# Block products for part of both 2048-row output projections

**Trace summary.** One profiled execution on the slowest core, in us unless ns is written; L12 is line 12 of the kernel. 1 busy time (PEld: TensorE's weight loads), 2 busy tenths in 40 slices (PEclk: granted clock), 3 DMA queues, 4 the chain that ended last, 5 costly groups with the idle time before them and its releaser, 6 DMA issues.

```text
span 1303.0 us, 17714 instructions
## 1 busy us (share of the span) xinstructions
PE 1293.0 (99%) x6826; PEld 1093.0 (84%) x6826; DVE 826.7 (63%) x1200; ACT 586.1 (45%) x976; POOL 454.0 (35%) x208
## 2 busy tenths in 40 slices
PE   9999999999999999999999999999999999999998
PEld 7888888888778888888888787898879999998886
DVE  7999728233292466665434575567989999985442
ACT  5224323222333466656633345568464444443223
POOL 2444544444444442452544342323430000015441
PEclk9999999999999999999999999999999999999999
DMA  4333423333723422226143345433323223323331
GB/s 163 97 97 105 128 83 97 97 97 97 274 81 97 129 65 82 82 64 212 49 161 97 114 146 153 125 104 124 96 67 130 98 99 113 114 83 112 113 95 67
DMA packets 47870, 143.60 MB, mean 110 GB/s; under 512 B 6032, under 2 KB 6032, under 8 KB 47024
## 3 DMA queue, kind: packets, MB, share of 16 engines
q1 hardware_dynamic: 43984, 129.88, 32.0%
q10 hardware_dynamic: 3808, 12.64, 2.7%
HBM read 121.46 MB, written 10.49 MB: 101 GB/s over the span
## 4 chain that ended last, share of the span: by engine, by line
PE 95%; ACT 1%; DVE 1%; issue 1%; DMA 1%; POOL 0%; SPq 0%; POOLq 0%; ACTq 0%
PE bank L1867 30%; PE bank L1869 30%; PE bank L1868 30%; PE bank L2039 2%; PE bank L2028 1%; PE bank L2029 1%; DMA x<-x_in 1%; PE bank L1891 0%; POOL w_lo L624 0%; DVE zv L1600 0%; ACT f_prob_t L871 0%; PE bank L2354 0%; PE bank L2184 0%; PE bank L2185 0%; ACT pool_xg L718 0%
## 5 line engine op out<-in xcount | busy, mean ns | idle before, releaser
L624 POOL TENSOR_TENSOR w_lo<-raw,w_hi 128x1024 fp32r<-128x1024 f32 (+1 forms) x146 | 359.7, 2467 | 543.9 <-ACT w_hi L692 543.7
L692 ACT ACTIVATE w_hi<-raw 128x1024 fp32r<-128x1024 f32 x149 | 156.2, 1054 | 233.7 <-PE bank L1869 183.3
L669 POOL TENSOR_TENSOR w_lo<-raw,w_hi 128x1024 fp32r<-128x1024 f32 x22 | 53.5, 2437 | 263.3 <-DVE w_lo L1724 204.7
L1867 PE MATMUL bank<-y_hi,w_hi 128*128 128x512 f32 x256 | 101.5, 396 | 0.0
L1868 PE MATMUL bank<-y_lo,w_hi 128*128 128x512 f32 x256 | 101.3, 396 | 0.0
L1869 PE MATMUL bank<-y_hi,w_lo 128*128 128x512 f32 x256 | 101.2, 395 | 0.0
L1867 PE MATMUL bank<-pool_xg,w_hi 128*128 128x512 f32 x248 | 98.5, 397 | 0.2 <-POOL w_lo L624 0.2
L1868 PE MATMUL bank<-pool_xg,w_hi 128*128 128x512 f32 x248 | 98.1, 396 | 0.0
L1869 PE MATMUL bank<-pool_xg,w_lo 128*128 128x512 f32 x248 | 98.1, 395 | 0.0
L1867 PE MATMUL bank<-right,w_hi 128*128 128x256 f32 x336 | 94.4, 281 | 0.0
L1869 PE MATMUL bank<-right,w_lo 128*128 128x256 f32 x336 | 94.1, 280 | 0.0
(11 more groups left out here) (410 smaller groups left out, 3549.0 us busy)
## 6 DMA issues: line engine op xcount, KB each, us to landing
raw<-stream SPq DMA_DIRECT2D x187, 512.0 KB, 3.6
raw_x<-stream SPq DMA_DIRECT2D x18, 512.0 KB, 4.7
spill<-x ACTq DMA_DIRECT2D x2, 2048.0 KB, 6.8
xg_spill<-mla_xg ACTq DMA_DIRECT2D x2, 2048.0 KB, 11.9
rope_q<-turned_hl SPq DMA_DIRECT2D x64, 64.0 KB, 2.5
zx<-xg_spill SPq DMA_DIRECT2D x2, 1536.0 KB, 8.6
stacked<-fq SPq DMA_DIRECT2D x24, 128.0 KB
stacked<-fk SPq DMA_DIRECT2D x24, 128.0 KB
```

Source lines behind the costliest of these rows:

```text
L624: pool.tensor_tensor(w_lo[:, j % RING, 0:width], raw[:, j % RAW, 0:width], plain(w_hi[:, j % RING, 0:width]), ALU.subtract).then_inc(tile_ ...
L669: pool.tensor_tensor(w_lo[:, s, 0:D], raw[:, d % RAW, 0:D], plain(w_hi[:, s, 0:D]), ALU.subtract).then_inc(tile_lo, 1)
L692: act.activation(w_hi[:, t % RING, 0:width], raw[:, t % RAW, 0:width], ACT.Copy).then_inc(tile_hi, 1)
L1867: pe.matmul(target, a_hi, b_hi, start=start, stop=False)
```

**Timings so far.**

- median of 3 runs: 1304.52 us (1303.99 to 1305.34)
- the profiled execution: 1304.71 us, span 1303.0 us
- TensorE busy: 1293.0 us, 99% of the span
- VectorE, ScalarE, GpSimd busy: 826.7, 586.1, 454.0 us
- chain that ended last: TensorE 95%
- granted TensorE clock: full in all but the last slice
- load of a weight tile (512 KB), issue to landing: 3.6 us median

**Computes.**

```python
# pool_layer:  y = mixed * silu(z)          (512 x 2048)
return x + y @ w_out                        # w_out: 2048 x 1024
# mla_layer:   y = o.reshape(B, S, 2048) * silu(z)
return x + y @ w_out                        # w_out: 2048 x 1024
# after each: rmsnorm over the 1024 columns of x, then the next projection
```

**Change tried.** The inner dimension of both projections is cut in halves of eight blocks. The first half of all eight chunks is computed as before (one tile each), and so is the second half of chunks 6 and 7. The second half of chunks 0 to 5 is computed in three pairs. Each pair is a 2 x 2 block product: two halves of the inner dimension, two output chunks, two halves of the tokens, computed with seven block products in place of eight. Each product is 4 inner blocks x 3 matmuls of 256 columns. They need four sums of blocks of y (t1 to t4), made once for each projection, and four sums of blocks of weights for each pair (from its "direct" and "crossed" tile); VectorE makes all of these and their low parts, ScalarE their high parts. ScalarE copies the first product out of its bank, negated; VectorE combines the seven with x. The tiles are in the order of OUT_TILES. The raw slots of a pair are reloaded only when its weight sums are made.

```diff
+T_ORDER = (0, 1, 3, 2)
...
+OUT_TILES = (*(("first", m) for m in range(5)), ("direct", 0), ("crossed", 0), ("first", 5), ("direct", 1), ("crossed", 1),
+             ("first", 6), ("direct", 2), ("crossed", 2), ("second", 6), ("first", 7), ("second", 7))
+OUT_AT = {tile: i for i, tile in enumerate(OUT_TILES)}
+OUT_PAIRS = 3
+FIRST_BANK = (0, 1, 2, 3, 4, 1, 6, 7)
+CELL_BANKS = ((5, 6, 7, 0), (2, 3, 4, 5), (0, 1, 5, 2))
+OUT_SIGNALS, OUT_CUTS = 5, 6
+OUT_SUMS = 3
+HALF_K = PC // 2
+
+
+def out_blocks(kind, i):
+
+    if kind in ("first", "second"):
+        return [(k + HALF_K * (kind == "second"), i) for k in range(HALF_K)]
+    rows = (2, 3) if kind == "direct" else (3, 2)
+    return [(4 * r + c, 2 * i + n) for n, r in enumerate(rows) for c in range(4)]
+
+
+def out_pair(stage, i):
+
+    return OUT_PAIRS * (stage == "mla_out") + i
...
+            def out_loads(stage):
+
+                for j in range(7, len(OUT_TILES) - 1):
+                    kind, i = OUT_TILES[j - RAW]
+                    if kind in ("direct", "crossed"):
+                        sp.wait_ge(out_summed, OUT_SUMMED + OUT_SUMS * (out_pair(stage, i) + 1))
+                    load(0, TILE[stage] + j)
...
+            def out_stage(stage, n, gained, square, first=0):
+
+                def weight_casts(i):
+                    p = out_pair(stage, i)
+                    act.wait_ge(out_summed, OUT_SUMMED + OUT_SUMS * (p + 1))
+                    act.wait_ge(out_product_done, PRODUCT_DONE + OUT_SIGNALS * p)
+                    for r in range(2):
+                        act.activation(out_w_hi[:, r, :], out_sums[:, r, :], ACT.Copy).then_inc(out_cast, 1)
+
+                def copy_first(i):
+                    if i:
+                        act.wait_ge(n.x_ready, 2 * i)
+                    p = out_pair(stage, i)
+                    act.wait_ge(out_product_done, PRODUCT_DONE + OUT_SIGNALS * p + 1)
+                    act.activation(out_parts[:, 0, :], cells(stage, i)[0][:, TOKENS[0]], ACT.Copy, scale=-1.0).then_inc(first_copied, 1)
+
+                if first == 0:
+                    split_tile(stage, 0, 0)
+                done = 4 * (stage == "mla_out")
+                for i, t in enumerate(T_ORDER):
+                    act.wait_ge(t_summed, T_SUMMED + done + i + 1)
+                    act.activation(out_t_hi[:, t], out_t[:, t], ACT.Copy).then_inc(t_cast, 1)
+                for k in range(1, PC):
                     split_tile(stage, 0, k)
-                    if k >= 3 and k % 2:
-                        norm_chunk((k - 3) // 2)
-                norm_chunk(DC - 1)
+                    if k in (5, 8, 11):
+                        copy_first((k - 5) // 3)
+                    if k in (3, 7, 10):
+                        weight_casts((3, 7, 10).index(k))
+                    if k in (7, 10):
+                        first_chunk = 2 * (k == 10)
+                        square(first_chunk)
+                        square(first_chunk + 1)
+                    if k == 13:
+                        act.wait_ge(out_product_done, PRODUCT_DONE + OUT_SIGNALS * out_pair(stage, OUT_PAIRS))
+                        for c in range(4):
+                            gained(c)
+                        for c in (4, 5):
+                            gained(c)
+                            square(c)
+                    if k == 14:
+                        gained(6)
+                        square(6)
+                gained(DC - 1)
+                square(DC - 1)
...
+            def right_operands(stage, ready, y_count):
+
+                done, cuts = 4 * (stage == "mla_out"), OUT_CUTS * (stage == "mla_out")
+                b11, b12, b21, b22 = (block_of(z, 2 + r, half) for r in range(2) for half in range(2))
+                t1, t2, t3, t4 = (out_t[:, i] for i in range(4))
+                dve.wait_ge(ready, PC)
+                dve.tensor_tensor(t1, b12, b11, ALU.subtract).then_inc(t_summed, 1)
+                dve.wait_ge(t_summed, T_SUMMED + done + 1)
+                dve.tensor_tensor(t2, b22, t1, ALU.subtract).then_inc(t_summed, 1)
+                dve.wait_ge(t_summed, T_SUMMED + done + 2)
+                dve.tensor_tensor(t4, b21, t2, ALU.subtract).then_inc(t_summed, 1)
+                dve.tensor_tensor(t3, b12, b22, ALU.subtract).then_inc(t_summed, 1)
+                dve.wait_ge(t_summed, T_SUMMED + done + 4)
+                dve.wait_ge(y_hi_done, y_count)
+
+                def y_block_low(r):
+                    c = slice(4 * r, 4 * (r + 1))
+                    dve.tensor_tensor(y_lo[:, c, :], z[:, c, :], plain(y_hi[:, c, :]), ALU.subtract).then_inc(t_cut, 1)
+
+                def t_block_low(i):
+                    dve.wait_ge(t_cast, T_CAST + done + T_ORDER.index(i) + 1)
+                    dve.tensor_tensor(out_t_lo[:, i], out_t[:, i], plain(out_t_hi[:, i]), ALU.subtract).then_inc(t_cut, 1)
+
+                y_block_low(2)
+                t_block_low(3)
+                y_block_low(3)
+                t_block_low(1)
+                t_block_low(2)
+                t_block_low(0)
+
+            def residual(stage, n, xg_hi, xg_lo, gain, pairs):
+
+                def take(m):
+                    dve.wait_ge(tile_used, TILE[stage] + OUT_AT["first", m] + 1)
+                    dve.tensor_tensor(x[:, m, :], out_bank(stage, FIRST_BANK[m])[:], x[:, m, :], ALU.add).then_inc(bank_taken, 1)
+
+                def take_last(m):
+                    dve.wait_ge(tile_used, TILE[stage] + OUT_AT["second", m] + 1)
+                    dve.tensor_tensor(x[:, m, :], out_bank(stage, FIRST_BANK[m])[:], x[:, m, :], ALU.add).then_inc(n.x_ready, 1)
+
+                def weight_sums(i):
+                    p, t = out_pair(stage, i), TILE[stage] + OUT_AT["direct", i]
+                    for u in (t, t + 1):
+                        dve.wait_ge(tile_loaded[u % RAW], 16 * (u // RAW + 1))
+                    dve.wait_ge(out_cut, OUT_CUT + 2 * p)
+                    direct, crossed = raw[:, t % RAW, 0:D], raw[:, (t + 1) % RAW, 0:D]
+                    dve.tensor_tensor(halves(out_sums[:, 1, :]), halves(direct), both(crossed[:, HALF_D:D]), ALU.add).then_inc(out_summed, 1)
+                    dve.wait_ge(out_summed, OUT_SUMMED + OUT_SUMS * p + 1)
+                    dve.tensor_tensor(out_sums[:, 0, HALF_D:D], out_sums[:, 1, HALF_D:D], direct[:, 0:HALF_D], ALU.add).then_inc(out_summed, 1)
+                    dve.wait_ge(out_summed, OUT_SUMMED + OUT_SUMS * p + 2)
+                    dve.tensor_tensor(out_sums[:, 0, 0:HALF_D], out_sums[:, 0, HALF_D:D], crossed[:, 0:HALF_D], ALU.add).then_inc(out_summed, 1)
+
+                def weight_lows(i):
+                    p = out_pair(stage, i)
+                    for r in range(2):
+                        dve.wait_ge(out_cast, OUT_CAST + 2 * p + r + 1)
+                        dve.tensor_tensor(out_w_lo[:, r, :], out_sums[:, r, :], plain(out_w_hi[:, r, :]), ALU.subtract).then_inc(out_cut, 1)
+
+                def combine(i):
+                    p, m = out_pair(stage, i), 2 * i
+                    c, a, b, d = cells(stage, i)
+                    u4, u2, u3 = (out_parts[:, j, :] for j in range(1, 4))
+                    product = PRODUCT_DONE + OUT_SIGNALS * p
+                    dve.wait_ge(bank_taken, BANK_TAKEN + 2 * out_pair(stage, 0) + m + 2)
+                    dve.wait_ge(first_copied, FIRST_COPIED + p + 1)
+                    dve.wait_ge(out_product_done, product + 2)
+                    settle(dve.tensor_tensor(u2, c[:, TOKENS[1]], out_parts[:, 0, :], ALU.add))
+                    dve.wait_ge(out_product_done, product + 3)
+                    settle(dve.tensor_tensor(x[:, m, :], b[:], x[:, m, :], ALU.add))
+                    dve.wait_ge(out_product_done, product + 4)
+                    settle(dve.tensor_tensor(u3, d[:, TOKENS[0]], u2, ALU.add))
+                    settle(dve.tensor_tensor(halves(x[:, m + 1, :]), halves(x[:, m + 1, :]), both(u3), ALU.add))
+                    dve.wait_ge(out_product_done, product + 5)
+                    settle(dve.tensor_tensor(u4, a[:, TOKENS[1]], u2, ALU.add))
+                    dve.tensor_tensor(halves(x[:, m, :]), halves(x[:, m, :]), out_parts[:, 0:2, :], ALU.subtract).then_inc(n.x_ready, 1)
+                    dve.tensor_tensor(x[:, m + 1, :], a[:], x[:, m + 1, :], ALU.add).then_inc(n.x_ready, 1)
+
+                def low(k):
+                    low_chunk(n, k, xg_hi, xg_lo, gain)
+
+                def total(k):
+                    sum_chunk(n, k, pairs)
+
+                weight_sums(0)
+                for m in range(3):
+                    take(m)
+                weight_lows(0)
+                take(3)
+                take(4)
+                weight_sums(1)
+                combine(0)
+                weight_lows(1)
+                total(0)
+                total(1)
+                take(5)
+                weight_sums(2)
+                combine(1)
+                weight_lows(2)
+                total(2)
+                total(3)
```

(152 more changed lines are left out.)

16 lines of the change are left out of this document (7 added, 9 removed).

**Outcome.** New time over old: 1.0059, so slower.

The changed kernel takes 1312.3 us (median, 1311.75 to 1312.85), the kernel before 1304.8 us: ratio 1.0059, 95% interval 1.0048 to 1.0069. It is slower by 7.5 us, clear of the noise. The profiled execution has a span of 1310.6 us, against 1303.0.

What follows compares the result with a forecast made beforehand. The prediction took the kernel as bound in both projections by the number and pace of TensorE's matmuls. From 1304.5 us it took off 7.2 us saved and added 4 us of waits: 1301.3 us, range 1296.5 to 1310.

Steps and rivals of the forecast that it cites:

- The saving: TensorE, each projection: 144 wide matmuls out (33.3 us), 252 narrow ones in (29.7 us), 3.6 us less, 7.2 us in all.
- the 4 us for waits: TensorE waiting in the second projection: some 3 us at the fourth product, about 1 us over the other pairs.
- VectorE stretched by GpSimd: VectorE's SBUF operations beside GpSimd's low parts: 1.46 us on average, 2.26 us for the norm's sums, from 0.69.
- the raw slots held for the sums: Weight sums, 2.8 us a pair on VectorE, must be done before raw slots reload with the next two tiles (3.6 us).
- the copy behind a split: ScalarE copies a pair's first product only behind the split of the second of the next two tiles.
- the second projection as the worse one: TensorE reaches the first pair 20 us after y's last chunk there, against 28 us after its start in the first projection.
- The first pair of the second projection, 3 us: TensorE was expected to wait some 3 us there, at the fourth product.
- All other pairs, 1 us: TensorE was expected to wait about 1 us over all pairs but the first of the second projection.
- The way named for the other side: VectorE yields for each whole low part; sums 7 us later; waits 3 and 10 us; 1310 us. Chance of slower: 0.27.

**Why the prediction was wrong.**

The forecast was 1301.3 us, from 7.2 us saved on TensorE less 4 us of waits, in a range of 1296.5 to 1310 us. The kernel took 1312.3 us, against 1304.8 before.

**The main cause.** While GpSimd subtracts two tensors in SBUF to make the low part of a weight tile, VectorE's own operations on two tensors in SBUF stand still: 1024 columns took 3.43 us in place of 1.21, 2048 took 4.49 in place of 2.29, both 2.2 us more beside a subtraction of 2.40 us. The change gave VectorE a sequence of such operations that TensorE waits for, and tied the reload of the only two raw slots to its end. TensorE lost 14.2 us to waits in the two projections (4.4 and 9.9 us), twice what the products save. With GpSimd's subtraction replaced by fills that kept it about as long (two of 0.94 us and 16 columns of the subtraction), all waits went and the kernel took 1297.5 us, with the slots held as before. With the collisions left in but the sums made from data that was there, and no slot held, it took 1302.3 us, and 4.6 of the 14.2 us stayed. So the holding alone cost nothing, the collisions alone 4.6 us, and both together 14.2: VectorE halted, and a sequence with no slack behind it.

**The saving was right.** It was put at 144 wide matmuls less 252 narrow ones for each projection, 33.3 - 29.7 = 3.6 us. The projections shrank from 89.65 to 85.95 us and from 84.17 to 80.4 us once nothing waited, 3.7 and 3.8 us.

**The step that failed is the 4 us for waits.** The forecast named VectorE stretched by GpSimd, the raw slots held for the sums, the copy behind a split, and the second projection as the worse one, and all of that is there. The sum had some 3 us of waiting at the first pair of the second projection and about 1 us at all other pairs, 4 us in all; the two projections lost 14.2 us.

- **The first pair of the second projection, 3 us:** TensorE was idle there for 3.4 us (2.1 at its start, 1.25 at the fourth product). The size was near, in part by luck, since no working stood behind it. The stretch had been taken as an average (1.46 us in place of 0.69 on 512 columns). VectorE's y and t blocks took 20.6 us and 14.0 us when GpSimd made 16 columns only, so they were 6.6 us late. TensorE comes to the first pair about 22 us after y is complete, where the forecast had 20.
- **All other pairs, 1 us:** this is the term that was far off. TensorE was idle for 8.1 us at the other five pairs, 3.1 in the first projection and 5.0 in the second. Each pair's sums free the slots for the next pair's tiles: sums, load (3.6 us), split, low part, load, sums. That loop took 15.6 and 17.7 us in the second projection, and TensorE needs 15.5 us for a pair and the tile beside it. So the lateness of the first pair was never made up, and each new collision came on top: the three pairs there cost 3.4, 3.3 and 1.7 us.
- **The place:** the forecast saw one place to wait, the fourth product. There is a second at the start of each pair, where TensorE needs a bank that VectorE empties, and for the second and third pairs VectorE had queued that behind the next sums, which at the second pair waited for a load (5.5 us). These starts cost 6.1 us (2.1 and 4.0), the fourth products 5.3 us, as the profile counts them; the rest of the 14.2 us is short delays and matmuls that don't overlap across a gap.

**The way named for the other side was the one taken.** It had VectorE halted for the whole of each low part, the sums 7 us later, waits of 3 and 10 us, and 1310 us. Measured were y and t blocks that ended 6.6 us later, waits of 4.4 and 9.9 us, and 1312.3 us. It was priced as the edge of the range, but the rows ahead of the forecast already spoke for a halt of most of a GpSimd operation of 2.4 us: the norm's sums stood at 2.26 us on average, and the longest low part of y at 2.48 us, both in place of 0.69.

**It isn't the order of the queues.** With the copy moved ahead of the split on ScalarE the waits at the fourth product went, and most came back at the starts of pairs: 8.9 us idle in place of 11.5. A granted clock of 0.62 and 0.63 in two stretches of 4.5 us then cost 3.2 us: 1312.9 us. With the combination moved ahead of the next sums on VectorE the kernel took 1330.5 us, since the sums came 2.7 us and then 7.1 us later and the loads hang on them.

The Trainium skill, GPSIMD Engine Reference, section Key points, has GpSimd share its SBUF interfaces with VectorE, with contention when VectorE has two SBUF inputs. The traces agree with that rule: an addition with one operand in PSUM kept 0.68 us beside a GpSimd subtraction (at 288.65 us), one with both in SBUF went from 0.69 to 2.77 us.

What stays open: how much of the 9.9 us a third raw slot in the unshortened kernel would save; it wasn't tried, and neither was the same change with the low parts on another engine. Nor is it parted how much of the 14.2 us goes back to the wait for the loads and how much to the late release of the slots.

**What to carry to other kernels.**

When work is moved to an idle engine, price it by what it takes beside its neighbours, not alone, and take the worst row, not the mean, where the next engine waits for a sequence of such operations. Where an operation holds a buffer of a short ring, follow the loop once around (release, load, split, use) and compare it with the time the consumer takes for the same tiles: with 15.6 us against 15.5 us every delay is kept, and any reordering that makes the holder wait for the consumer closes the loop. A saving of 3.7 us in 84 us is gone with two waits of 2 us.

**What the runs showed of the hardware.**

- A fill on GpSimd doesn't disturb VectorE, a subtraction of as many columns does: beside two fills of 0.94 us each VectorE's 1024 columns took 1.21 to 1.24 us, beside the subtraction up to 3.43 us.
- It works the other way too: in the kernel with fills GpSimd's subtraction of 16 columns, 0.22 us when alone, took 1.61 us at 658.93 us. It ended at 660.54, just behind a VectorE operation on two tensors in SBUF that ran from 658.18 to 660.46 and kept its 2.28 us. The one that began first ran on, the other stood still. In the changed kernel the full subtraction took up to 3.22 us beside VectorE (at 252.92 us), against 2.40.
- A wait costs more than its length when TensorE's clock falls. With the combination moved up, after a wait of 5.2 us that ended at 288.29 us, the granted clock was 0.50 (1.2 of 2.4 GHz), and 12 matmuls took 2.70 us in place of 1.43. After a wait of 2.1 us the clock stayed at 1.00 in the changed kernel, but after one as long it was 0.62 on average over 4.5 us with the copy moved up, where 24 matmuls took 4.45 us in place of 2.8, and 0.67 over 5.0 us with the sums made from data that was there.
